# Down projection of a two-FFN block: one semaphore wait for each Strassen-like unit, and two units moved to earlier chunks

**Trace summary.** The page is one execution under the profiler, slowest core; times in us unless marked ns, Lnnn a source line. Parts: engine busy times, 40 slices in busy tenths (PEclk is TensorE's granted clock), DMA queues, the critical chain, the costliest instruction groups (busy, mean ns, idle before and its releaser), DMA issues.

```text
span 2673.2 us, 35435 instructions
## 1 busy us (share of the span) xinstructions
PE 2656.7 (99%) x12168; PEld 2209.5 (83%) x12168; DVE 1983.4 (74%) x2419; ACT 1406.1 (53%) x1666; POOL 433.7 (16%) x771
## 2 busy tenths in 40 slices
PE   9999999999999999999999999999999999999998
PEld 7888888888888888888888888888888888888887
DVE  6888887776777555878888865566588888886776
ACT  5555555544455444455565653455665555555443
POOL 1221212000012000122332301223102112120000
PEclk9999999999999999999999999999999999999999
DMA  7666766656577676777677666677557666676564
GB/s 250 213 217 204 225 209 190 211 190 200 165 199 214 211 214 194 198 207 232 199 215 230 191 210 204 206 236 228 170 181 240 207 203 217 197 220 201 188 202 150
DMA packets 324282, 550.46 MB, mean 206 GB/s; under 512 B 62576, under 2 KB 63472, under 8 KB 323920
## 3 DMA queue, kind: packets, MB, share of 16 engines
q1 hardware_dynamic: 263520, 504.00, 60.3%
q0 software_dynamic: 27840, 41.06, 5.8%
q10 hardware_dynamic: 32816, 4.01, 1.0%
HBM read 519.53 MB, written 2.16 MB: 195 GB/s over the span
## 4 chain that ended last, share of the span: by engine, by line
PE 90%; DVE 6%; issue 2%; ACT 1%; DMA 1%; POOL 0%; DVEq 0%; ACTq 0%; SPq 0%
PE J L861 25%; PE J L863 25%; PE J L868 25%; PE A L1052 2%; PE A L1053 2%; PE A L1054 2%; DVE wl L2037 2%; PE J L1052 1%; PE J L944 1%; PE J L1053 1%; PE J L1054 1%; DVE down_form_l L2457 1%; ACT wh L1421 1%; PE J L901 1%; PE J L904 1%
## 5 line engine op out<-in xcount | busy, mean ns | idle before, releaser
L2037 DVE TENSOR_TENSOR wl<-raw,wh 128x1024 fp32r<-128x1024 f32 x846 | 1025.9, 1221 | 480.8 <-ACT wh L1421 470.4
L1421 ACT ACTIVATE wh<-raw 128x1024 fp32r<-128x1024 f32 x846 | 888.0, 1058 | 904.2 <-PE J L868 784.3
L861 PE MATMUL J<-wh,ul 128*128 128x512 f32 x2192 | 855.6, 390 | 0.8 <-DVE J L2325 0.8
L863 PE MATMUL J<-wh,uh 128*128 128x512 f32 x2192 | 853.1, 389 | 0.0
L868 PE MATMUL J<-wl,uh 128*128 128x512 f32 x2192 | 586.0, 389 | 0.0
L861 PEld LDWEIGHTS J<-wh,ul 128*128 128x128 f32 x2192 | 411.5, 188 | 85.9 <-issue 1.2
L868 PEld LDWEIGHTS J<-wl,uh 128*128 128x128 f32 x2192 | 411.5, 188 | 85.6
L863 PEld LDWEIGHTS J<-wh,uh 128*128 128x128 f32 x2192 | 411.6, 188 | 84.6
L720 POOL DMA_DIRECT2D hraw<-turned x320 | 173.2, 550 | 717.5 <-DVE turned L2231 706.9
L861 PE MATMUL J<-wh,hidl 128*128 128x512 f32 x584 | 227.4, 389 | 0.0
L863 PE MATMUL J<-wh,hidh 128*128 128x512 f32 x584 | 227.2, 389 | 0.0
(11 more groups left out here) (412 smaller groups left out, 3332.7 us busy)
## 6 DMA issues: line engine op xcount, KB each, us to landing
raw<-in_ffn_w_dram SPq DMA_DIRECT2D x424, 512.0 KB, 4.3
raw<-in_w_in_dram SPq DMA_DIRECT2D x257, 512.0 KB, 4.2
unit_raw<-in_ffn_w_dram SPq DMA_DIRECT2D x80, 512.0 KB, 6.2
raw<-in_w_ssd_out_dram SPq DMA_DIRECT2D x64, 512.0 KB, 3.7
raw<-in_w_pool_out_dram SPq DMA_DIRECT2D x32, 512.0 KB, 3.9
raw<-in_w_mix_out_dram SPq DMA_DIRECT2D x32, 512.0 KB, 5.6
down_raw<-in_ffn_w_dram SPq DMA_DIRECT2D x24, 512.0 KB, 6.7
hraw<-turned POOLq DMA_DIRECT2D x320, 32.0 KB, 2.7
```

What stands on the lines that cost most here:

```text
L861: nc.tensor.matmul(o[:, t], b, wh[:, r, kk], start=(begin(k, t) and kk == 0), stop=False, skip_group_check=over)
L863: nc.tensor.matmul(o[:, t], a, wh[:, r, kk], start=False, stop=False, skip_group_check=over)
L1421: nc.scalar.activation(wh[:, r, kks], raw[:, r, kks], ACT.Copy).then_inc(high, 1)
L2037: nc.vector.tensor_tensor(wl[:, r, kks], raw[:, r, kks], wh[:, r, kks].bitcast(F32), ALU.subtract).then_inc(low, 1)
```

**Old kernel.**

| what | value |
|---|---|
| time, median of 3 runs (lowest, highest) | 2674.01 us (2673.51, 2674.24) |
| the profiled execution: time, span | 2675.16 us, 2673.2 us |
| TensorE matmuls, busy (share of the span) | 2656.7 us (99%) |
| VectorE, busy | 1983.4 us (74%) |
| ScalarE, busy | 1406.1 us (53%) |
| DMA, mean | 206 GB/s |
| granted TensorE clock, mean | 0.999 of full speed |

**Task.**

```python
def swiglu(u, w1, w3, w2):
    return (jax.nn.silu(u @ w1) * (u @ w3)) @ w2

    f = swiglu(rms_norm(h, ffn1_pre_g[i]), ffn1_w1[i], ffn1_w3[i], ffn1_w2[i])
    h = h + 0.5 * rms_norm(f, ffn1_post_g[i])
    ...
    f = swiglu(rms_norm(h, ffn2_pre_g[i]), ffn2_w1[i], ffn2_w3[i], ffn2_w2[i])
    return h + 0.5 * rms_norm(f, ffn2_post_g[i])
```

**Patch.** TensorE's waits in front of a unit are cut to the one on `down_unit_low`, with VectorE taking over a wait on `down_x_low` so that this one semaphore implies the others. Some repeated waits in front of plain chunks of the first pair go as well. In the second pair the third unit moves from chunk 19 to 18 and the fourth from 27 to 25, and `DOWN_MADE` now says explicitly where making begins: as before for all but the fourth unit of the second pair, which begins at 21 instead of 22. The load of the fourth unit's weights moves from 27 to 26. As the order of plain chunks depends on the last unit's place, two more chunks of the second column block now stand behind the last chunk of the first block in that pair.

```diff
-    DOWN_AT = ((22, 30), (3, 11, 19, 27))
-    DOWN_LOADS = ({12: (0, 0), 30: (0, 1), 38: (1, 0)}, {11: (1, 1), 19: (1, 2), 27: (1, 3)})
+    DOWN_AT = ((22, 30), (3, 11, 18, 25))
+    DOWN_LOADS = ({12: (0, 0), 30: (0, 1), 38: (1, 0)}, {11: (1, 1), 19: (1, 2), 26: (1, 3)})
     DOWN_BEFORE = (16, 14)
+    DOWN_MADE = ((17, 25), (-4, 6, 14, 21))
...
-                    if begin and p == 0:
-                        pe.wait_ge(t_moved[0], use(0, ("hidden", f, NP - 1)))
-                    elif begin:
+                    if begin and p > 0:
                         pe.wait_ge(job_squares, squares_of(("down", f, 2 * p - 1)) + 1)
-                    if p == 0:
-                        split_wait(DOWN_UNITS[p][u])
-                    pe.wait_ge(down_x_high, n + 1)
-                    pe.wait_ge(down_x_low, n + 1)
-                    pe.wait_ge(down_unit_high, 4 * (n + 1))
                     pe.wait_ge(down_unit_low, 4 * (n + 1))
...
-                        if k >= (NP - 1) * M // CK:
+                        if p == 0 and c == 0 and k == (NP - 1) * M // CK:
                             pe.wait_ge(t_moved[0], use(0, ("hidden", f, NP - 1)))
                         token_chunks(("down", f, 2 * p + c), hidh, hidl, range(k, k + 1), CF - 1,
-                                     before=split_wait if p == 0 else None, over=True,
+                                     before=split_wait if p == 0 and c == 0 else None, over=True,
...
-                    unit_of(1, u, d1 + DOWN_AT[1][u] - 5)
+                    unit_of(1, u, d1 + DOWN_MADE[1][u])
...
                     if part == 0:
+                        dve.wait_ge(down_x_low, n + 1)
                         l = nc.vector.tensor_tensor(down_one_l[:], down_raw[:, 0], down_unit_h[:, 0:2].bitcast(F32), ALU.subtract)
```

More of the change, by code:

```diff
@@ L1713, in early_squares @@
                     job_square(("down", f, j), squares_of(("down", f, j)), slice(j, j + 1))
-                unit_of(0, 0, d0 + 17)
-                unit_of(0, 1, d0 + 25)
+                unit_of(0, 0, d0 + DOWN_MADE[0][0])
+                unit_of(0, 1, d0 + DOWN_MADE[0][1])
                 to(d0 + DOWN_AT[0][-1] + 1)
@@ L1719, in ffn @@
                 early_squares(0)
-                unit_of(1, 0, d0 + 36)
+                unit_of(1, 0, first(("down", f, 2)) + DOWN_MADE[1][0])
                 to(end(("down", f, 1)))
```

**Outcome.** Run time stayed within half a per cent, up by 0.45%.

| what | before | after |
|---|---|---|
| time, median (lowest, highest), 6 runs each | 2673.81 us (2673.49, 2674.43) | 2685.84 us (2683.08, 2688.39) |
| ratio after to before, 95% interval | | 1.0045 (1.0034 to 1.0055) |
| the profiled execution: time, span | 2675.16 us, 2673.2 us | 2684.36 us, 2682.1 us |
| granted TensorE clock, mean | 0.999 | 0.997 |

The change costs 12.0 us, 0.45%.

The account below looks back on a forecast made before the run. The prediction took TensorE to bound the down products, stopped only by late operands. From 2674.0 us, +10.9 us for earlier units, 0 us for merged waits and -2.3 us for the tail gave 2682.6 us, range 2679.2 to 2685.0 us.

Parts of the forecast that it names:

- lateness: Third and fourth units of the second pair, each FFN: lead falls from five chunks to four, TensorE waits 2.72 us longer, +10.9 us.
- Merged waits worth nothing: Waits in front of down units: those already met cost nothing, so merging them gives 0 us.
- The rival: Ten down units begun five chunks ahead: 0.33 us each is semaphore handling, preparation keeps up; 2668.4 us; over 0.2% faster 0.06.
- The tail: Last held chunks of down in two FFNs: their wait for VectorE's split should go, -2.3 us.

**Why the direction was right and the range too low.**

**The cause.** Most of the loss is lateness. The change asks for two units of each FFN four chunks after their making begins instead of five, and the chain of VectorE and ScalarE that makes them is 15.15 us long before and after. TensorE starts such a unit 3.87 us after the last group of matmuls before it, instead of 1.24 us: 4 x 2.63 = +10.5 us. The forecast had 4 x 2.72 = 10.9 us for it, one chunk's time for each unit, from the same chain. The size of the wait was right: against a kernel with the merged waits but the old places, where such a unit starts after 1.16 us, the wait grows by 2.71 us. With the making begun one chunk sooner, and the loads of these weights with it, the four waits of 2.8 us were gone and the time was 2670.73 us, 0.12% below the kernel before (interval 0.02% to 0.21%); so the lead, and not the new chunks, costs the time.

**The step that failed.** The forecast counted a longer wait as the wait alone: "4 x 2.72 = +10.9 us". That put at nothing, without a reason, what TensorE's clock does behind a standstill. Behind two of the four waits in the profiled execution the granted clock fell to 0.50, the 1.2 GHz level, and those units took 6.50 and 7.75 us instead of 4.89 us, 1.6 + 2.9 = 4.5 us more. That the clock falls because TensorE stood still was shown by eleven further matmuls put into each wait: the units were just as late, 3.87 us after the group, the clock stayed at 1.00, and the median fell from 2685.84 to 2680.64 us, by 5.2 us. The range ended 2.4 us above the forecast, too little for this. The clock on record for each run fits: its mean was 0.999 in all seven runs with the added matmuls; without them it was 0.998 in the shortest (2683.08 us), 0.996 in the longest (2688.39 us) and 0.997 in the other four. So each of the six runs of the changed kernel lost some clock, and not all the same. The Trainium skill, in "TensorE: Matmul & The Clock Gate", Part 1, says of the rise to the full clock at a kernel's start that its place varies from run to run; here the loss behind a standstill varies, between equal waits and between runs. How many falls the other five runs had, and why two of four equal waits brought one, no trace here shows.

**Merged waits worth nothing.** The forecast gave 0 us, by a unit that is made seven chunks ahead and starts at full pace behind all its waits. Right within what the times can tell: with the waits merged alone the kernel took 2672.86 us against 2673.76 us, ratio 0.9996 (0.9987 to 1.0006), and the distance between two late units went from 26.98 to 26.91 us. The reason was only partly right. The forecast called the whole 0.33 us by which a unit made five chunks ahead starts late lateness of data; the trace before has 0.18 us of it, and 0.15 us between the end of VectorE's last subtraction and the unit's start, which the single wait cuts to 0.05 us. The rival, that all of it is the handling of semaphores, wanted 3.3 us; by the trace 0.25 us of the 0.33 us stays at each such unit.

**The tail.** The forecast took 2.3 us off, since seven chunks instead of five stand behind the pair's sums. Right: the wait of the held last chunks is gone from the trace, and with the units at the new chunks and the lead restored the kernel took 2.1 us less than with the merged waits alone.

**The sum.** By medians, the merged waits are -0.9 us (2673.76 to 2672.86), the new places with the lead kept -2.1 us (to 2670.73), the shorter lead with the standstill filled +9.9 us (to 2680.64) and the clock +5.2 us (to 2685.84). In rows: 10.5 us of lateness, 4.5 us of clock, -2.3 us of the tail and about -0.3 us of the merged waits at the six other late units (at the moved ones the 10.5 us hold it) make +12.4 us; the medians differ by 12.0 us. That the two are so close is in part luck, as the profiled execution after, which gives the 4.5 us, was 1.5 us below its median. The spans of the two profiled executions differ by 8.9 us only, because the first unit of down starts 1.7 us sooner in the one after (539.37 against 541.11 us) and the stretch between the two FFNs' down products is about 1.5 us shorter than the change explains (from the last unit of the first FFN to the first unit of the second it takes 1800.76 us, where 1797.91 us of before, two more chunks of 2.72 us and 1.1 us less of the tail would make 1802.2 us). That is as much as single executions of one kernel differ (3.6 us over 23 runs of the kernel before).

**What to carry to other kernels.**

Where engines are tied by a ring of chunks, write down for every helper chain its length in chunks of the engine that it feeds: here the chain of 15.15 us is five and a half chunks of 2.72 us, a lead set just long enough left 0.33 us of waiting, and one chunk less cost a whole chunk, 2.7 us, each time. Price a new standstill of TensorE twice, once for the wait and once for the clock behind it, and take the second as a chance for each wait rather than a constant. Move the point where a chain begins together with the point where its product is used.

**What the runs showed of the hardware that was not expected.**

A standstill of about 2.8 us within a stretch that was otherwise dense was followed by a granted clock of 0.50 behind two of four such waits, and the clock was back at 1.00 about 3.4 us after the unit's start in one case and 6 us after it in the other. At the lower level the 512-column matmuls start 0.43 us apart instead of 0.23 us. Eleven matmuls of no use, 2.5 us of work in each wait, were enough to keep the clock at 1.00, and made the kernel faster.

Waits that are already met when the queue reaches them showed no cost at the unit with a long lead (0.91 us from the group to the unit, full pace, before and after). At units that do wait, the first matmul came 0.15 us after the end of VectorE's last subtraction with four or more waits in front of it and 0.05 us after it with the merged one, and a third of that saving was lost again at the second matmul.
